# Expert result rows written by a row list instead of a plain copy, with the tables zeroed beforehand

**Profiler page.** One profiled execution on the slowest core, in us unless ns is written; L12 is line 12 of the kernel. 1 busy time (PEld: TensorE's weight loads), 2 busy tenths in 40 slices (PEclk: granted clock), 3 DMA queues, 4 the chain that ended last, 5 costly groups with the idle time before them and its releaser, 6 DMA issues.

```text
span 1957.7 us, 22022 instructions
## 1 busy us (share of the span) xinstructions
PE 1906.7 (97%) x8622; PEld 993.4 (51%) x8622; DVE 796.0 (41%) x2049; ACT 431.9 (22%) x885; POOL 87.2 (4%) x116
## 2 busy tenths in 40 slices
PE   8999999999999889999999999999989999999999
PEld 6886644444444335544455444444433474564565
DVE  4653354221121143445635322212114438886663
ACT  2000111011111024156311111111102532124553
POOL 0000000000000010022100000000002000000000
PEclk9999999999999999999999999999989999999999
DMA  9805499999999983220459999999999331120000
GB/s 363 190 30 239 156 407 399 427 428 427 428 427 427 424 341 142 86 78 8 176 197 405 401 427 428 428 428 428 425 424 355 158 135 44 44 86 1 12 12 22
DMA packets 49558, 512.23 MB, mean 262 GB/s; under 512 B 5408, under 2 KB 7584, under 8 KB 19488
## 3 DMA queue, kind: packets, MB, share of 16 engines
q1 hardware_dynamic: 40992, 480.77, 60.2%
q0 software_dynamic: 8448, 29.89, 4.1%
HBM read 484.29 MB, written 26.35 MB: 261 GB/s over the span
## 4 chain that ended last, share of the span: by engine, by line
PE 87%; DMA 6%; DVE 3%; ACT 2%; issue 1%; POOL 1%; SPq 0%; DVEq 0%; ACTq 0%
PE ps L1125 21%; PE ps L1169 10%; PE ps L1092 8%; PE ps L533 6%; PE ps L1991 6%; PE ps L744 5%; PE ps L1540 5%; DMA ring<-in_wexp 5%; PE ps L1708 4%; PE ps L2323 3%; PE ps L1739 2%; PE ps L2363 2%; PE ps L2180 1%; PE ps L1194 1%; PE ps L2344 1%; PE ps L2385 1%
## 5 line engine op out<-in xcount | busy, mean ns | idle before, releaser
L1125 PE MATMUL ps<-ring,arena 128*48 128x512 f32 x1632 | 416.2, 602 | 20.7 <-issue 11.9
L1125 PEld LDWEIGHTS ps<-ring,arena 128*48 128x48 f32 x1632 | 121.5, 124 | 249.3 <-issue 247.1
L1138 DVE TENSOR_TENSOR arena<-arena,ps 48x512 f32<-48x512 f32 x64 | 44.1, 690 | 432.0 <-ACT arena L1132 431.9
L1092 PEld LDWEIGHTS ps<-arena,h 128*128 128x128 f32 x1024 | 158.8, 190 | 46.2 <-issue 46.2
L1092 PE MATMUL ps<-arena,h 128*128 128x192 f32 (+1 forms) x1024 | 174.8, 325 | 0.0
L1169 PE MATMUL ps<-ring,arena 128*48 128x512 f32 x704 | 159.1, 593 | 4.4 <-DMA ring<-in_wexp 3.2
L1125 PE MATMUL ps<-arena 128*48 128x512 f32 x416 | 141.4, 594 | 0.9 <-issue 0.9
L1132 ACT ACTIVATE arena<-ps 48x512 f32<-48x512 f32 x64 | 37.8, 590 | 449.9 <-PE ps L1125 449.9
L1991 PE MATMUL ps<-ring,arena 128*128 128x512 f32 (+3 forms) x384 | 132.7, 500 | 0.8 <-DVE arena L371 0.8
L1540 PE MATMUL ps<-ring,arena 128*128 128x512 f32 x256 | 112.3, 593 | 1.0 <-DMA ring<-in_wall 1.0
L744 PE MATMUL ps<-ring,arena 128*128 128x512 f32 x256 | 112.8, 594 | 0.1
(11 more groups left out here) (311 smaller groups left out, 2274.3 us busy)
## 6 DMA issues: line engine op xcount, KB each, us to landing
ring<-in_wexp SPq DMA_DIRECT2D x140, 2048.0 KB, 23.4
arena<-in_wexp SPq DMA_DIRECT2D x46, 2048.0 KB, 19.5
ring<-in_wall SPq DMA_DIRECT2D x25, 2048.0 KB, 8.6
ring<-in_wexp SPq DMA_DIRECT2D x12, 1024.0 KB, 16.2
y_d<-arena POOLq DMA_DIRECT2D x60, 192.0 KB, 7.1
yo_d<-gbuf SPq DMA_DIRECT2D x2, 4032.0 KB, 58.5
ring<-in_wall SPq DMA_DIRECT2D x3, 1536.0 KB, 7.5
xs_d<-h POOLq DMA_DIRECT2D x8, 512.0 KB, 3.8
```

The costliest lines, as they stand in the source:

```text
L1092: mm = pe.matmul(banks[4 + t % 2][:, k * 4 * CAP + z0:(k + 1) * 4 * CAP], h[:, i, kk * P:(kk + 1) * P], RT["sel"][:, NT * (p_ % 2) + i, z0 ...
L1125: mm = pe.matmul(outs[m], xeT[:, e_ // 4 % 2, k, e_ % 4 * CAP:(e_ % 4 + 1) * CAP], ws[m][:, k, :], start=(k == 0), stop=(k == KT - 1))
L1138: dve.tensor_tensor(hh[0:CAP, e_ % 2, :], sl[0:CAP, e_ % 2, :], banks[1][64:64 + CAP, :], ALU.mult).then_inc(S["hh"], 1)
```

**Timings so far.**

| | us |
|---|---|
| median of three runs | 1958.0 |
| profiled execution | 1959.4 |
| its span, first to last instruction | 1957.7 |
| PE busy | 1906.7 (97%) |
| DVE busy | 796.0 (41%) |
| ACT busy | 431.9 (22%) |
| POOL busy | 87.2 (4%) |

**Reference program.**

```
h = x
for i in 0, 1:
    h = h + mixer_i(rmsnorm(h))        # 0: short convolution; 1: gated linear recurrence
    h = h + hier_moe(rmsnorm(h))       # below
    h = h + sigmoid(rmsnorm(h) @ w_ple_gate + b) * (p @ w_ple)
x = rmsnorm(h); x = hybrid attention layer(x)

hier_moe: a router picks, for each token, one group of 8 experts and 2 experts in it (32 experts)
    y[token] = sum over its 2 experts of weight * ((silu(x @ w_gate[e]) * (x @ w_up[e])) @ w_down[e])
```

**Change tried.** Each of experts 0 to 29 now writes its result rows by an indirect copy: row s of the buffer goes to the table row named in a list `y_at`, and a row whose number is beyond the table is skipped. DVE makes the list in five small operations at the head of `dve_places`: number 30 s + e where s is less than the expert's count, and 2^20 more where it isn't. POOL waits for the list once per layer (`tabs`), ahead of expert 0's copy; the same semaphore, one higher, replaces `ovf`. Table rows that are skipped are filled beforehand: SP issues, behind each `yo_d` fill, a fill of that layer's `y_d` in the same form with 60 pieces of 2 KB per partition. The waits on `cy` go from 32 to 64. `posi` and `ovf_i` are one buffer for both layers.

```diff
-        posi = [sb(f"posi{l}", [P, 16], I32) for l in range(2)]
-        ovf_i = [sb(f"ovfi{l}", [P, NOVF + 1], I32) for l in range(2)]
+        posi = [sb("posi", [P, 16], I32)] * 2
+        ovf_i = [sb("ovfi", [P, NOVF + 1], I32)] * 2
+        y_at = sb("y_at", [P, NE - 2], I32)
...
                              zrow[0:CAP, :].unsqueeze(1).broadcast_to([CAP, 2 * NOVF, 512])).then_inc(S["cy"], 16)
+                sp.dma_start(y_d[l].rearrange("(s b) (z d) -> s (b z) d", b=NE - 2, z=2),
+                             zrow[0:CAP, :].unsqueeze(1).broadcast_to([CAP, 2 * (NE - 2), 512])).then_inc(S["cy"], 16)
...
             if l == 0:
-                dve.wait_ge(S["cy"], 32)
+                dve.wait_ge(S["cy"], 64)
...
+            no, rows = RT["cum"], RT["base"]
+            st.did(dve.tensor_scalar(no, cnt, cs("tok")[:, 0:1], float(ABSENT_ROW), ALU.is_le, ALU.mult))
+            TS(RT["sg"][:, 0:1], cs("tok")[:, 0:1], float(NE - 2), ALU.mult)
+            st.wait()
+            st.did(dve.tensor_scalar(rows, cs("iotas")[:, 0:NE], RT["sg"][:, 0:1], None, ALU.add))
+            st.wait()
+            TT(rows, rows, no, ALU.add)
+            st.wait()
+            dve.tensor_copy(y_at[:, 0:NE - 2], rows[:, 0:NE - 2]).then_inc(S["tabs"], 1)
...
-                pool.dma_start(y_d[l].rearrange("(s b) d -> b s d", b=NE - 2)[e_], yy[0:CAP, j, :]).then_inc(S[f"ys_{j}"], 16)
+                if e_ == 0:
+                    pool.wait_ge(*M("tabs", l, 1))
+                pool.indirect_dma_start(out=y_d[l], out_offset=bass.IndirectOffsetOnAxis(ap=y_at[0:CAP, e_:e_ + 1], axis=0), in_=yy[0:CAP, j, :], in_offset=None,
+                                        bounds_check=CAP * (NE - 2) - 1, oob_is_err=False).then_inc(S[f"ys_{j}"], 16)
```

More of the change, by code:

```diff
@@ L28 @@
 TAKEN = 3.1e38
+ABSENT_ROW = 1 << 20
 SCALE = 0.125
@@ L117, in build @@
         LAYER = dict(gu=NE, sl=NE, hh=NE, ht=NE, hTc=NE, dn=NE, ya=NE, yb=NE, xt=NE + 2, xtc=NE + 2, sel=NE // 4 + NT, pp=8, ppc=8, cmb=8, pg=8, pl_t=8, sg=8,
-                     ple_h=8, r_mm=4, r_lg=4, r_oh=4, r_cum=3, r_cnt=5, r_dif=2, r_exp=2, hot=8, ixmm=1, ix=1, ovf=1, tw=1, tt=1, ttc=1, tmm=8, tadd=8,
+                     ple_h=8, r_mm=4, r_lg=4, r_oh=4, r_cum=3, r_cnt=5, r_dif=2, r_exp=2, hot=8, ixmm=1, ix=1, tabs=2, tw=1, tt=1, ttc=1, tmm=8, tadd=8,
                      xs=16 * NT, yg=16, ple_a=16, ys=16 * (NE - 2) // 2, pT=16, plb=16, wp=16, gu_a=32, dn_a=16)
@@ L1033, in dve_places @@
             st.did(dve.tensor_copy(ovf_i[l][:, 0:NOVF], RT["eo"]))
-            dve.tensor_copy(ovf_i[l][:, NOVF:NOVF + 1], cum[:, 31:32]).then_inc(S["ovf"], 1)
+            dve.tensor_copy(ovf_i[l][:, NOVF:NOVF + 1], cum[:, 31:32]).then_inc(S["tabs"], 1)
             for r in range(2):
@@ L1225, in overflow_blocks @@
         def overflow_blocks(e, l):
-            e.wait_ge(*M("ovf", l, 1))
+            e.wait_ge(*M("tabs", l, 2))
             return e.value_load(ovf_i[l][0:1, NOVF:NOVF + 1], min_val=0, max_val=NOVF)
@@ L1377, in ovf_begin @@
             if k == 0:
-                e.wait_ge(S["cy"], 32)
+                e.wait_ge(S["cy"], 64)
                 e.wait_ge(*M("xs", l, 16 * NT))
```

**Effect.** The edit cost 0.88% of the run time.

The changed kernel takes 1978.0 us (median of 4 runs, 1975.7 to 1980.3) beside 1958.6 us (4 runs) for the kernel before. The ratio is 1.0088, with a 95% interval of 1.0072 to 1.0105: slower by 14 to 21 us. The profiled execution took 1978.9 us, with a span of 1977.1.

The account below looks back on a forecast made before the run. In the experts PE and the DMA weight stream were both taken as full, with delays to PE ahead of them not absorbed. Terms 13.4 + 1.7 − 2.0 + 0 + 0 = +13.1 took the 1958.0 us median to 1971, range 1960 to 1978.

Parts of the forecast that it names:

- the likeliest case: Whole kernel: the forecast's own case, stall plus clock loss less a small skipping gain; 1966 to 1977 us, chance 0.55.
- rival B: Experts' row copies: skipped rows cost what written ones do, last copy late; 1973.5 us, range 1970 to 1978, chance 0.12.
- Term 1: Ahead of the output product: two new fills delay its first unit, so PE stalls 13.4 us.
- Term 2: Product behind the stall: PE's granted clock falls after idling, costing 1.7 us, bounds 0 to 3.4.
- Term 3: Experts' stages: skipped rows relieve the weight stream by 1 us per layer, −2 in all; bounds 0 to 4.8 per layer.
- Terms 4 and 5: Experts' indirect copies on POOL and five small DVE operations at expert 0: both taken as 0 us.
- A: Experts' stages: skipping relieves all DMA engines alike, −9.6 us for both layers; 1963.5 us, chance 0.22.
- the packet count: POOL's row copies: sign named to tell whether skipped rows' descriptors run anyway and cost what written ones do.
- C: Head of the output product: fills end in time, pieces below 0.176 us, no stall; 1948 to 1956 us, chance 0.06.
- D: Output product and experts: stall cut to about 8 us plus even relief of engines; about 1958 us, chance 0.05.

Follow-up runs that it names:

- fills_only: Kernel before plus the two y_d fills in SP's order and cy waits at 64, expert rows still written by plain copies: 1978.6 us, ratio 1.0096.
- behind: Changed kernel with both y_d fills issued by SP behind the output product's two units: 1960.4 us, ratio 1.0003.
- none_skipped: As `dealt128`, but the row list excludes no row, so indirect copies write all 48 rows of each expert: 1961.6 us, ratio 1.0011.
- fill128: Changed kernel with y_d fills in place but read from 128 partitions, 30 pieces of 1.5 KB each, instead of 48: 1959.5 us, ratio 0.9998.
- dealt128: As `fill128`, with slot j of an expert put in row 3 (j mod 16) + j div 16: 1952.6 us, ratio 0.9965.
- fill32: Changed kernel with y_d fills in place but read from 32 partitions, 90 pieces of 2 KB each: 1960.9 us, ratio 1.0001.

**Why the prediction came out as it did.**

The direction held, and so did the mechanism of the loss. 1978.0 lies at the very end of the stated range (1960 to 1978), 7 us over the forecast of 1971 and 1 us outside the likeliest case's own range. That end of the range was rival B's, which did not hold, so that the range was met in part by luck. Two terms of the sum were too small, and the gain in a third does not show.

- **Term 1, the stall.** Predicted 13.4 us, measured 16.7. Place, waiting instruction and cause were as described, and `fills_only` and `behind` show them. The size failed at "0.213 us a piece": three fills behind the first took 40.6, 28.2 and 37.9 us in place of 38.3, 26.8 and 38.3, together 106.7 in place of 103.4, so the last ended at 175.6 instead of 172.7; the unit followed by 5.8 as predicted (5.9). PE came 0.4 us earlier. One interval between two landings was taken as if exact, though the engines inside the first fill alone are 15 us apart (53.4 to 68.9 us).
- **Term 2, the clock.** Predicted one loss of 1.7 us, measured 3.1, within the bounds of 0 to 3.4. The rows taken were of 3 and 4 us of idling; behind 16.7 us the low level had begun in the stall and lasted about 6 us into the product. The value should have been nearer the upper bound, as the idle time was four times that of any row.
- Terms 1 and 2 together: 15.1 predicted, 19.8 in the profile.
- **Term 3, the skipped rows.** Predicted −1 per layer because of neighbouring rows, with −4.8 if all engines were relieved. Beside `none_skipped`, `fill128` gives 2.5 us for both layers and `dealt128` 9. The 2.5 can't be told from zero, and beside the kernel before there is nothing (`fill128` 0.9998, `behind` 1.0003, `fill32` 1.0001); so the −2 is not confirmed, and without it the sum would have come 2 us nearer. The conclusion from the fill's two speeds, neighbouring rows, is borne out by the dealing. The number of rows, 956, was exact. The reading that some 9 us of PE's idle time at the stage's end could be taken back was too high: some 4 us before expert 29 stayed even with nothing written. By the Trainium skill (DMA: Bandwidth & Descriptors, "Why a DMA increments its semaphore by 16 and not by 1") some of POOL's direct copies put partitions/16, rounded up, on each of 16 engines, which is three of 48. That the three are neighbours, and that it is so for this indirect copy, the dealing shows in its effect.
- **Terms 4 and 5** cost nothing that can be seen: `none_skipped` has all of the indirect copies and the list, with an interval that holds 1. The copies take 876 ns each on POOL in place of 517.
- **The rivals.** A (even relief) didn't happen, and was made to happen by dealing. B (skipped rows cost what written ones do) falls: 9 ns against 159; but the sign that the prediction named for it, the packet count, would have misled, as the count does not fall. C (fills in time, faster) needed pieces below 0.176 us; they took 0.211 to 0.226. D (a stall of about 8 us and even relief) had neither. In `fill128` the fills were in time, and the result was no gain: 0.9998. The 2 to 9.6 us given for that case are not reached, or at their lower end at most (the interval ends at 0.9990, 2 us).

**What to carry to other kernels.**

A transfer that nobody waits for is not free if something that is waited for stands behind it in the same queue: look at what is issued next and when it is needed, and put the filler behind it. A saving in DMA work counts only on the engine that finishes last, so deal what varies over all engines before leaving it out. And for a fill it matters from which partitions it is read: here 128 were fastest, and 32 were faster than 48 with the same number of pieces per engine, as if the ports that partitions share set the pace.

**What the runs showed of the hardware that was not expected.**

- A row that an indirect copy skips leaves a 4-byte packet of 9 ns (956 more packets under 512 B for 956 skipped rows), where a written row of 4 KB takes 159 ns.
- Two fills of 5.9 MB took together 74 to 79 us from 48 partitions, 62 from 32 and 32 from 128.
- A wait of 3.8 to 5.2 us stands before expert 29, where PE's program passes over the code for overflow blocks. With nothing written it was 4.2 us, though the weights had landed 7.4 us before its end.
- After 16.7 us without a matmul the granted clock stayed at 0.50 for some 6 us of work.
- POOL generates an indirect copy of 48 rows in 0.88 us, hardly less than a gather of 128 rows (0.95).
